# SiLU dealt to single steps and a convolution in pieces, in the DeltaNet heads of a hybrid layer

**Profile.** The page is one execution under the profiler, slowest core; times in us unless marked ns, Lnnn a source line. Parts: engine busy times, 40 slices in busy tenths (PEclk is TensorE's granted clock), DMA queues, the critical chain, the costliest instruction groups (busy, mean ns, idle before and its releaser), DMA issues.

```text
span 2439.3 us, 39995 instructions; the slowest of 8 cores (2426.9 to 2439.3 us)
## 1 busy us (share of the span) xinstructions
PE 1943.7 (80%) x12660; PEld 1220.6 (50%) x12660; DVE 1135.2 (47%) x3089; ACT 874.5 (36%) x2078; POOL 387.8 (16%) x632
## 2 busy tenths in 40 slices
PE   2246787787878787878988996596799999999993
PEld 0133565655555555655654442144366666566562
DVE  2415557565656565565657778725421111221106
ACT  1124646465555655564634334224311000111000
POOL 0112222222222322222210000011011110111000
PEclk8567768595958677676978986598899999999997
DMA  8983453535354444444454422199467666656552
GB/s 232 154 134 54 65 74 56 91 54 82 56 85 57 73 74 65 71 68 74 70 90 69 65 49 42 32 201 171 70 115 127 106 102 104 101 100 103 98 101 104
DMA packets 109527, 222.10 MB, mean 91 GB/s; under 512 B 9584, under 2 KB 62064, under 8 KB 109328
## 3 DMA queue, kind: packets, MB, share of 16 engines
q0 software_dynamic: 46224, 167.99, 42.9%
q1 hardware_dynamic: 63104, 51.55, 10.1%
HBM read 372.61 MB, written 14.86 MB: 159 GB/s over the span
## 4 chain that ended last, share of the span: by engine, by line
PE 63%; DVE 13%; issue 9%; DMA 7%; ACT 6%; DVEq 1%; POOL 0%; another core or an unknown queue 0%; ACTq 0%; SPq 0%; POOLq 0%
PE ps_f L1600 18%; PE ps_s L1600 12%; PE ps_f L801 11%; PE ps_i L945 5%; DMA wb<-w_ada 3%; PE ps_j L957 3%; PE ps_i L949 3%; DMA x<-xT 2%; DMA wb<-w_out 2%; PE ps_s L907 1%; PE ps_s L906 1%; ACT cqp L1016 1%; DVE oo L1287 1%; PE ps_s L908 1%; PE ps_s L894 1%
## 5 line engine op out<-in xcount | busy, mean ns | idle before, releaser
L801 PE MATMUL ps_f<-hT,wb 128*128 128x512 bf16 (+1 forms) x2240 | 464.2, 351 | 1.4 <-DMA wb<-w_in 1.3
L1016 ACT ACTIVATE cqp<-ps_i 128x512 fp32r<-128x512 f32 (+1 forms) x320 | 176.5, 551 | 319.7 <-PE ps_i L949 311.7
L1600 PE MATMUL ps_f<-yT,wb 128*128 128x256 bf16 (+1 forms) x1536 | 263.0, 330 | 18.7 <-ACT yT L1650 11.5
L801 PEld LDWEIGHTS ps_f<-hT,wb 128*128 128x128 bf16 x2240 | 206.6, 101 | 134.3 <-issue 26.0
L1600 PEld LDWEIGHTS ps_f<-yT,wb 128*128 128x128 bf16 x1536 | 151.0, 99 | 126.1 <-issue 32.8
L1600 PE MATMUL ps_f<-rtb,wb 128*128 128x512 bf16 (+1 forms) x1248 | 209.9, 327 | 0.0
L945 PE MATMUL ps_i<-cqp 128*128 128x128 f32 x512 | 140.4, 365 | 80.4 <-ACT cqp L1016 78.7
L1718 DVE TENSOR_TENSOR rtb<-rl 128x512 bf16<-128x512 f32 (+1 forms) x128 | 66.4, 556 | 274.4 <-ACT rl L1676 274.4
L1600 PE MATMUL ps_s<-yT,wb 128*128 128x512 bf16 (+1 forms) x1024 | 177.9, 332 | 9.9 <-DMA wb<-w_out 9.9
L1353 DVE TENSOR_TENSOR chr<-chr,ps_j 128x256 fp32r<-128x256 f32 x192 | 80.3, 418 | 226.4 <-PE ps_j L957 224.9
L1558 POOL DMA_DIRECT2D wb<-w x136 | 71.7, 528 | 625.8 <-PE ps_f L1600 372.9
(11 more groups left out here) (300 smaller groups left out, 3334.7 us busy)
## 6 DMA issues: line engine op xcount, KB each, us to landing
wb<-w POOLq DMA_DIRECT2D x136, 512.0 KB, 5.2
wb<-w_ada POOLq DMA_DIRECT2D x96, 512.0 KB, 9.2
wb<-w_in POOLq DMA_DIRECT2D x56, 512.0 KB, 7.6
bc<-scr_fm SPq DMA_DIRECT2D x128, 128.0 KB, 8.1
wb<-w_out POOLq DMA_DIRECT2D x32, 512.0 KB, 12.6
x<-xT SPq DMA_DIRECT2D x4, 2560.0 KB, 40.5
st_Cn<-stgb SPq DMA_DIRECT2D x32, 128.5 KB, 2.6
st_delta<-stg SPq DMA_DIRECT2D x64, 64.0 KB, 4.8
```

What stands on the lines that cost most here:

```text
L801: ins = e.matmul(PS[bank][:, 0:w], wb(i)[:, kc, :], hT[:, kc, c0:c1], start=kc == 0, stop=kc == 15)
L1016: e.activation(CQP[k % 2][:, 0:w].rearrange("p a d n -> p (a d n)").bitcast(F32R), PS['i'][:, 0:256 * w], AF.Copy)._wait_ge(sem('i_mm'), 6 ...
L1600: ins = e.matmul(PS[BK[j]][:, 0:HLEN[p]], wb(i)[:, kc, :], rhs, start=first and kc == 0, stop=last and kc == 15)
```

**Starting point.**

| what | value |
|---|---|
| time of the profiled execution | 2440.88 us |
| its span on the slowest core (core 7) | 2439.3 us |
| spans of the 8 cores | 2426.9 to 2439.3 us |
| mean granted TensorE clock of the cores | 0.816 to 0.825 |
| busy TensorE / VectorE / ScalarE / GpSimd | 1943.7 / 1135.2 / 874.5 / 387.8 us |
| 600 to 700 us (group A), busy of 100 us: TensorE / VectorE / ScalarE | 80.79 / 62.30 / 57.77 us |
| cqp (ScalarE, line 1016), 320 times | 176.5 us |
| SiLU of k and q / of v / of the gate (lines 1126, 1130) | 16.0 / 10.0 / 6.8 us |
| table loads at line 1126 / at line 1031 | 8 / 7 of 1283 ns |
| outer taps of the convolution (VectorE, lines 1409 and 1412), 24 times each | 36.4 / 32.6 us |
| row edges (VectorE, lines 1415 and 1417), 24 times each | 9.3 / 6.6 us |

**Task.**

```python
aqkv, ag, aa, ab, bq, bk, bv, bo, bi, bf = jnp.split(proj, split_idx, axis=-1)
if grid:   # latents: a row of 64 tokens is one sequence
    aqkv = conv_centred(aqkv.reshape(bn * rows, GRID_W, 3 * A_W), conv_w).reshape(bn, t, 3 * A_W)
else:
    aqkv = conv_centred(aqkv, conv_w)          # 3 taps
aq, ak, av = jnp.split(jax.nn.silu(aqkv).astype(f32), 3, axis=-1)
aq, ak = l2norm(aq), l2norm(ak)
...
ya = rmsnorm(oa_f + flip(oa_b), norm_a) * jax.nn.silu(ag)
```

**Modification.** SiLU of k, q, the two parts of the gate and v are done at (3, 5), (3, 6), (3, 7), (4, 1) and (4, 0), one in each, instead of all at (4, 0). The convolution of k and v is cut in three pieces (sequences 0-1, 2-3 and 4, that is 512, 512 and 256 columns), that of q in two, and each single step does one outer tap of a piece; the edges of a piece follow its second tap. Places that would lie beyond (3, 7) are moved back to (3, 7).

```diff
--- before.py
+++ after.py
@@ -692,9 +692,17 @@
     WAT = {}
     for i in range(ADA1 + NR, len(WL)):
         WAT.setdefault(WL[i - NR][1], []).append(i)
+    SILU = {(3, 5): ('k', 0), (3, 6): ('q', 0), (3, 7): ('g', 0), (4, 0): ('v', 0), (4, 1): ('g', 1)}
     CWI = [1, 0, 2]
-    CONV = {(1, 3): (0, 0), (1, 4): (0, 1), (1, 5): (0, 2), (2, 1): (1, 0), (2, 2): (1, 1), (2, 3): (1, 2),
-            (3, 3): (2, 0), (3, 4): (2, 1), (3, 5): (2, 2)}
+
+    CONV = {}
+    for _i, _at, _seqs in ((0, 11, ((0, 2), (2, 4), (4, 5))), (1, 17, ((2, 4), (4, 5))), (2, 27, ((0, 2), (2, 4), (4, 5)))):
+        for _n, _sq in enumerate(_seqs):
+            for _tap in range(2):
+                _t = min(_at + _n * 2 + _tap, 31)
+                CONV.setdefault((_t // 8, _t % 8), []).append((_i, _sq, _tap))
+            if _sq[0] < 4:
+                CONV[(_t // 8, _t % 8)].append((_i, _sq, 2))
     FILL = {}
     for it in range(-1, 13):
         for s, u, b, g in fill_of(it):
@@ -1115,19 +1123,22 @@
                             e.wait_ge(sem('qn'), h)
                     cw = P_CW + 24 + CWI[i] * 8 + h
                     e.activation(Y3[i][:, c0:NT], RAW[(3 * h + i) % 2][:, c0:NT], AF.Copy, scale=PR[:, cw:cw + 1]).then_inc(sem('ctr'), 1)
-                if h <= 7 and s == 4 and u == 0:
-                    if h >= 1:
-                        e.wait_ge(sem('f2_ps'), FPOS[('tv', h - 1, 1)] + 1)
-                    if h >= 3:
-                        e.wait_ge(sem('f2_fr'), FPOS[('ea', h - 3, 1)] + 1)
-                    for i in range(3):
+
+                if h <= 7 and (s, u) in SILU:
+                    kind, p = SILU[(s, u)]
+                    if kind == 'g':
+                        g = ('g', h, p)
+                        if p == 0 and h >= 3:
+                            e.wait_ge(sem('f2_fr'), FPOS[('ea', h - 3, 1)] + 1)
+                        evac_wait(g)
+                        e.activation(GR[h % 3][:, opart(p)], PS[FBANK[g]][:, 0:HLEN[p]], AF.Silu).then_inc(sem(FBANK[g] + '_fr'), 1)
+                    else:
+                        i = 'kqv'.index(kind)
+                        if i == 2 and h >= 1:
+                            e.wait_ge(sem('f2_ps'), FPOS[('tv', h - 1, 1)] + 1)
                         dst = Y3[i] if i < 2 else VSB
                         c0 = NE if i == 1 else 0
                         e.activation(dst[:, c0:NT], Y3[i][:, c0:NT], AF.Silu)._wait_ge(sem('conv'), 3 * h + i + 1).then_inc(sem('slu'), 1)
-                    for p in range(2):
-                        g = ('g', h, p)
-                        evac_wait(g)
-                        e.activation(GR[h % 3][:, opart(p)], PS[FBANK[g]][:, 0:HLEN[p]], AF.Silu).then_inc(sem(FBANK[g] + '_fr'), 1)
                 for kind, i, at in (('nk', 0, ((4, 7), (5, 0), (5, 2))), ('nq', 1, ((6, 0), (6, 1)))):
                     for p in range(len(at)):
                         if h <= 7 and (s, u) == at[p]:
@@ -1230,6 +1241,7 @@
         def evac_wait(g):
             e.wait_ge(sem(FBANK[g] + '_ps'), FPOS[g] + 1)
 
+        cvn = [0]
         for n in SLOTS:
             it, s = n // 8, n % 8
             h, b = it + 1, it - 7
@@ -1396,26 +1408,28 @@
                                                      cf('m01f' if dirs(m)[d] == 0 else 'm01b'), ALU.mult, ALU.mult)
                     ins.then_inc(sem('dw'), 1)
 
-                if h <= 7 and (s, u) in CONV:
-                    i, part = CONV[(s, u)]
+                for i, (q0, q1), tap in CONV.get((s, u), []) if h <= 7 else []:
                     ci3 = CWI[i] * 8 + h
-                    x, yv = RAW[(3 * h + i) % 2], Y3[i]
-                    c0 = 2 if i == 1 else 0
-                    x3, y3 = [v[:].rearrange("p (s t) -> p s t", s=5)[:, c0:5, :] for v in (x, yv)]
-                    x4, y4 = [v[:, 0:1024].rearrange("p (s c t) -> p s c t", s=4, c=4)[:, c0:4] for v in (x, yv)]
-                    base = 3 * (3 * h + i)
-                    if part == 0:
-                        e.wait_ge(sem('ctr'), 3 * h + i + 1)
+                    x3, y3 = [v[:].rearrange("p (s t) -> p s t", s=5)[:, q0:q1, :] for v in (RAW[(3 * h + i) % 2], Y3[i])]
+                    last = (q0, tap) == (4, 1)
+                    if tap == 0:
+                        if q0 == (2 if i == 1 else 0):
+                            e.wait_ge(sem('ctr'), 3 * h + i + 1)
                         e.scalar_tensor_tensor(y3[:, :, 1:256], x3[:, :, 0:255], PR[:, P_CW + ci3:P_CW + ci3 + 1], y3[:, :, 1:256],
                                                ALU.mult, ALU.add).then_inc(sem('cv'), 1)
-                    elif part == 1:
-                        e.scalar_tensor_tensor(y3[:, :, 0:255], x3[:, :, 1:256], PR[:, P_CW + 48 + ci3:P_CW + 49 + ci3], y3[:, :, 0:255],
-                                               ALU.mult, ALU.add)._wait_ge(sem('cv'), base + 1).then_inc(sem('cv'), 1)
+                        cvn[0] += 1
+                    elif tap == 1:
+                        ins = e.scalar_tensor_tensor(y3[:, :, 0:255], x3[:, :, 1:256], PR[:, P_CW + 48 + ci3:P_CW + 49 + ci3], y3[:, :, 0:255],
+                                                     ALU.mult, ALU.add)._wait_ge(sem('cv'), cvn[0])
+                        ins.then_inc(sem('conv' if last else 'cv'), 1)
+                        cvn[0] += 0 if last else 1
                     else:
+                        x4, y4 = [v.rearrange("p s (c t) -> p s c t", c=4) for v in (x3, y3)]
                         e.scalar_tensor_tensor(y4[:, :, 1:4, 0], x4[:, :, 0:3, 63], CWF[:, 0, ci3:ci3 + 1], y4[:, :, 1:4, 0],
-                                               ALU.mult, ALU.add)._wait_ge(sem('cv'), base + 2).then_inc(sem('cv'), 1)
+                                               ALU.mult, ALU.add)._wait_ge(sem('cv'), cvn[0])
                         e.scalar_tensor_tensor(y4[:, :, 0:3, 63], x4[:, :, 1:4, 0], CWF[:, 1, ci3:ci3 + 1], y4[:, :, 0:3, 63],
-                                               ALU.mult, ALU.add)._wait_ge(sem('cv'), base + 3).then_inc(sem('conv'), 1)
+                                               ALU.mult, ALU.add).then_inc(sem('cv'), 1)
+                        cvn[0] += 1
                 if h <= 7 and s == 6 and u == 3:
                     if h >= 2:
                         e.wait_ge(sem('qg'), 8 * (h - 1))
```

**Estimate beforehand.** Group A's heads were taken as bound by a TensorE, ScalarE eviction, VectorE addition chain; 7 x (1.3 + 1.5), about 20 us, plus 3 us for the clock gave 23 us saved: 2425 us, range 2395 to 2449 us.

**Outcome.** The kernel now needs 0.82% more time.

The changed kernel takes 2467.41 us (median of four executions) against 2447.57 us before, measured side by side: ratio 1.0082, 95% interval 1.0068 to 1.0097. It is about 20 us slower. The profiled execution has a span of 2467.3 us (core 5); before it was 2439.3 us.

What follows compares the result with a forecast made beforehand.

Steps and rivals of the forecast that it cites:

- the sum: Seven heads beside a chain: 7 x (1.3 + 1.5), about 20 us, plus 3 us for the clock, 23 us in all.
- the 4.09 us of waiting at the SiLU block: Group A's heads: TensorE's 4.09 us stand for the late cqp goes; net about 1 to 1.5 us a head.
- two more table loads: Second gate SiLU between Exp groups: two more loads of 1.28 us a head, at least 2 to 3 us delaying a cqp.
- the pieces win 0.3 us for each of six taps: Convolution taps on VectorE: 0.3 us saved each, less four further edge operations and their places, 1.5 us a head.
- The clock: After the stall: fall to 0.50 may come some microseconds later, perhaps 1 us a head; 3 us added in all.
- The strongest way to the slower side: Table loads and second gate SiLU on the chain, about 3 us a head; state updates 2 to 3 us later; 2458 us.

**Why the prediction was wrong.**

The forecast was 2425 us, 23 us faster; the kernel took 2467 us, 20 us slower.

The main cause of the measured outcome is that a GpSimd instruction, released early by the change, holds up VectorE on the chain; it stood in no term of the sum. Dealing the SiLUs out makes the SiLU of q end in tile step 3 instead of 4, and a third engine waits for it: GpSimd's square of k, 2.33 us long. It ran before in the time in which VectorE stood still behind the SiLU block. Now it starts at the end of tile step 3, together with VectorE's cast of the new head's state, and the cast takes 2.79 us instead of 0.22 (2.55 to 2.84 us in each of seven heads on all eight cores), with TensorE waiting 3.06 us for it. With nothing changed but that the square waits for one more SiLU, the kernel went from 0.82% slower than before to level with it (2442.68 against 2442.65 us; by the ratio 0.12% faster, interval -0.39% to +0.15%): 20 to 23 us, the whole measured loss.

Point by point:

- That the 4.09 us of waiting at the SiLU block go was right: with the SiLUs dealt out alone the distance between the evictions around the block shrinks from 5.72 to 1.65 us, and the kernel took 2430.14 us against 2442.65, 12 us faster; I had put 9 us on it, net of the table loads.
- That two more table loads put 2 to 3 us a head in the way was right in kind and a little large. With the square later, and the second gate SiLU ahead of the Exps, so without the two loads, the kernel took 2427.30 to 2431.75 us, against 2442.68 us with them: 1.5 to 2.2 us a head.
- That the pieces win 0.3 us for each of six taps, 1.5 us a head net, is the step that failed within the sum. With the pieces alone the kernel took 2455.70 us (one execution), 13 us more than before. The shorter taps do help where they were looked at: the distance between evictions that holds the second tap shrinks from 4.55 to 3.74 us in tile step 1 and from 5.31 to 4.08 in tile step 3. But a tap and its edges (1.2 us) now stand right ahead of VectorE's state update, where nothing stood before, and the distance across the step's border grows from 3.17 to 4.09 us and from 3.22 to 4.25 (with the pieces alone). So tile steps 1 and 3 come out even (0.11 us longer and 0.19 us shorter), and the cost of the pieces is left in tile step 2 (1.40 us a head longer, by the falls of the clock told below) and in a start of the scan that is 4 us later, in part since a tap of head 0 is held by the square of k there too. The gain was counted at the place that the change relieves, and the cost at the place to which it moves the work was only named.
- The clock: I allowed 3 us for a later fall behind the SiLU block. With the SiLUs dealt out alone tile step 4 has 3.9 us at full clock, before the change 3.7; what that is worth no run separates. What the sum lacked is that the pieces add falls to 0.50 in tile step 2, where projections run at full clock before: 27 to 35 of 56 preparations in each of the six kernels profiled with pieces, none in the two without. In the changed kernel 32 falls on eight cores lengthen the tile step by 2.23 us each, which is 9 us for one core; in the kernel with the pieces alone 27 falls at 2.41 us are 8 of its 13 us.
- The strongest way to the slower side was given as 2458 us, by table loads on the chain and state updates 2 to 3 us later. With the pieces the update at the end of tile step 3 does come later, its cast by 1.06 us and not by 2 to 3; but this way too missed the hold, so that the time lay outside even that.

The steps that failed are thus two: the pieces' gain (10 us forecast, 13 us lost), and the silent assumption that an engine off the path, GpSimd, would not matter when its start moves (20 to 23 us). Of the 43 us between forecast and measurement each is about half.

That GpSimd would matter could be seen ahead. The trace of before showed the square's waits on ScalarE's SiLU (29.7 us in seven heads), and so that it would start earlier:

```profile
L752 POOL TENSOR_TENSOR raw<-ycv 128x1280 bf16<-128x1280 f32 x8 | 18.5, 2311 | 29.7 <-ACT ycv L1126 29.7
```

The two halves of the change do not add: alone they give -12 and +13 us, together +20. The pieces push the cast about 1.1 us later (2.62 instead of 1.56 us behind the last eviction of tile step 3, where the square starts at 3.0 us), and this puts it under the early square: with the square as early, but the second tap of v's middle piece and its edges moved behind the state update, the cast took 0.22 us again and the kernel was 0.35% slower than before instead of 0.82%. With the SiLUs alone the same square holds a mask addition for 2.4 us, which costs the chain no more than 0.4 us.

**What to carry to other kernels.**

When an instruction is moved earlier, list who waits for its semaphore on every engine, and look at what VectorE will do while a long GpSimd instruction that it releases runs: an instruction of VectorE that works from SBUF alone can be held for all of it, even one of six elements. Cutting a long instruction into pieces helps the wait behind it only if each piece's new place is checked for what stands right behind there. And when two changes go in together, run each alone: here one of the halves is the improvement (2430 us), and the other turns it into a loss.

**What the runs showed that was not expected.**

- A hold adds about the length of the GpSimd instruction, whatever is held. Under a square of 2.33 us a cast of 128 elements a partition took 2.79 us instead of 0.22, an edge of 6 took 2.46 instead of 0.23, and a mask addition of 512 took 3.04 instead of 0.68: 2.2 to 2.6 us more. The 67 additions with one input in PSUM that overlapped a square (0.42 us) were not held.
- The record of the held instruction begins ahead of the record of the one that holds it, by 0.36 us for the cast (686.20 against 686.56) and 0.08 us for the edge (678.09 against 678.17). The starts do not tell which of the two had to wait; the ends do.
- A switch between Exp and SiLU cost 1.28 us of ScalarE and no more here: the load at 695.88 begins 0.02 us after the Exp ahead of it ends, and the SiLU starts at 697.17. The Trainium skill, page "ScalarE: Activation LUTs", under "What ACT_TABLE_LOAD costs", gives 1283 ns for the load, which these rows match, and about as much again for a drain, which they do not show.
